# Sliding-window attention and the output block of a decoder layer in one program

## The chip, the core and the metric

The kernel runs on one core of a Trainium2 chip. The engines are TensorE (PE), VectorE (DVE), ScalarE (ACT), GpSimd (POOL) and SyncE (SP), which issues nearly all DMAs; each takes its instructions in its own order and they wait for each other through semaphores. The metric is the time of one execution on the device in microseconds. Three runs of the kernel before took 3630.38, 3635.97 and 3639.22 us; the median is 3635.97.

## The reference

The kernel computes one inference step of a 2-layer decoder trunk over 1024 prompt tokens and 8 sample tokens, in float32 (D = 1024). The part of a layer that matters here:

```
x += RMSNorm_post([A ; B] @ w_o)         # A: sliding window attention, 8 q heads, 2 kv heads, window 128, sinks
                                         # B: HGRN2 branch, 4 heads of 128 (computed in the stage ahead)
x += RMSNorm_post(CrossAttn(RMSNorm_pre(x), K/V of 256 memory tokens))

p = exp(s - m) / (sum(exp(s - m)) + exp(sink - m))    # the attention's softmax
mem_k, mem_v = RMSNorm(mem) @ w_xk, RMSNorm(mem) @ w_xv   # independent of x
q = RMSNorm_pre(x) @ w_xq
```

## The kernel before, in words

**Weights.** Every weight matrix is cut into slabs of 128 x 1024 which come from HBM in one stream, in the order of `weight_visits()`. A slab is loaded by SP into one of two raw buffers (`load_slabs`, L225), rounded by ACT to its high part (`split_hi`, L234), and its low part is the difference, made by POOL (`split_lo`, L242) or, for 13 slabs a layer that `LOW_ON_DVE` names, by VectorE (L251). A matmul with a slab is three matmuls (`mm3`, L257 to L259): high by high, high by low, low by high. Three slots hold split slabs. `FREE[m]` says how many visits of slabs must be over before slab m may take its slot, and `split_hi(act, fits_after(v))` splits all slabs whose slot is free once v visits are over; it stands at fixed places of ACT's program. The raw buffer of slab m is free when the low part of slab m - 2 is made.

**The window stage** (`stage_window`, L379). The attention of the 1024 tokens is done in 16 groups (8 blocks of 128 queries by two halves of the heads). Group g goes through scores (PE, L447), scaling, mask and maximum (DVE, `before`, L588 to L598), exponentials (ACT, `exps`, L526), sums and division (DVE, `after`, L603 to L606), turning the probabilities (PE, `turn`, L457), copying them out of PSUM (ACT, `copy`, L535), and the product with the values (PE, `values`, L470). PE does the scores three groups ahead. In each group PE also does one memory unit, a projection of 256 memory tokens with one slab (24 matmuls of 256 columns into PSUM bank 7), to keep it busy beside the softmax: 16 units, 8 for the values and 8 for the keys. DVE evacuates a unit (L611), and behind each two of the value units PE turns them (L494) and ACT copies them (L557). Attention outputs (L550, L580) and the rows of branch B (L569, L632) are split into high and low parts as input of the output projection.

**The output and query stage** (`stage_output_query`, L1288) is a program of its own: all engines meet at the boundary. Tokens are in three chunks of 384, 384 and 264 columns. The output projection has 24 units (slab k, chunk c) of 24 matmuls; each slab in turn serves chunks 0 and 1, and then the slabs are swept backwards for chunk 2. ACT squares and copies each result (L1478, L1481), DVE adds the squares (L1553). When a chunk's 8 units are done: mean (PE), root (ACT), reciprocal (L1565), normalisation (L1572), residual update (L1579), high part (ACT, L1494) and low part (DVE, L1589) of the input of the query projection, whose 24 units follow, and the squares for the next norm. The residual stream is reloaded from HBM at the beginning of the stage in one DMA of 4 MB (L1350), because the window stage works in its tile `xT`. The attention of the 8 sample tokens is done in small pieces between the output units.

## Time and profile before

| What | Value |
|---|---|
| median of three runs | 3635.97 us |
| the profiled execution | 3634.12 us, span 3632.3 us |
| PE busy | 3359.7 us, 92% of the span |
| DVE busy | 2360.1 us, 65% |
| ACT busy | 1193.9 us |
| POOL busy | 677.1 us |
| window stage and output stage, first layer | from about 421 to 778 us |
| the same, second layer | from about 2220 to 2577 us |

A busy PE is one that has matmuls in flight; what a change can win there is the idle time between them, and the stretches in which its clock is granted at half. Idle time of the other engines matters only where PE waits for them in the end.

### The profile page before, as it was taken

What the parts mean: (1) busy time and instruction counts of PE and PEld (TensorE: products, weight loads), DVE (VectorE), ACT (ScalarE), POOL (GpSimd) and SP (SyncE); (2) the same over time, 40 slices, a digit from 0 to 9 for tenths busy, and PEclk for the clock granted to TensorE, in tenths of its full rate; (3) what the DMA queues carried; (4) which work ended last, traced back from release to release, by engine and by line L of the source; (5) the groups of instructions that cost most, each with busy time, mean ns of one, the idle gap of its engine ahead of it and who ended that gap; (6) DMA issues with size and microseconds to landing.
All of it is one profiled execution on the core that took longest, in us unless ns stands there. A gap on an engine that the chain in (4) does not pass through costs nothing. (4 is left out here: it accounts for less than half of the span.)

```text
span 3632.3 us, 49879 instructions
## 1 busy us (share of the span) xinstructions
PE 3359.7 (92%) x20860; PEld 3139.7 (86%) x20860; DVE 2360.1 (65%) x3509; ACT 1193.9 (33%) x1849; POOL 677.1 (19%) x274
## 2 busy tenths in 40 slices
PE   6999789889999999999989997798899999999997
PEld 6999768778599999999879996698786999999996
DVE  6776781824276777767787777737334676776766
ACT  5342362424232222222344424533333322212222
POOL 1111132011132122121111111311122212122120
PEclk8999899999999999999999998999999999999998
DMA  4111223212421111111121122322033111111111
GB/s 163 42 42 63 69 82 117 76 47 76 174 68 47 42 53 44 44 47 42 56 75 40 48 65 67 105 105 70 30 130 143 56 41 53 41 47 47 41 53 54
DMA packets 67807, 245.74 MB, mean 68 GB/s; under 512 B 7936, under 2 KB 19456, under 8 KB 62208
## 3 DMA queue, kind: packets, MB, share of 16 engines
q1 hardware_dynamic: 67008, 242.32, 19.6%
q8 instruction: 165, 2.70, 0.3%
q14 instruction: 58, 0.48, 0.0%
q10 hardware_dynamic: 576, 0.24, 0.0%
HBM read 214.20 MB, written 23.04 MB: 65 GB/s over the span
## 5 line engine op out<-in xcount | busy, mean ns | idle before, releaser
L257 PE MATMUL ps<-hh,w_hi 128*128 128x344 f32 (+2 forms) x4320 | 1420.6, 329 | 112.2 <-issue 26.0
L259 PE MATMUL ps<-hh,w_lo 128*128 128x344 f32 (+2 forms) x4320 | 1392.8, 322 | 0.0
L258 PE MATMUL ps<-hl,w_hi 128*128 128x344 f32 (+2 forms) x4320 | 1392.4, 322 | 0.0
L242 POOL TENSOR_TENSOR w_lo<-w_raw,w_hi 128x1024 fp32r<-128x1024 f32 x270 | 676.9, 2509 | 2892.7 <-ACT w_hi L234 2892.7
L257 PEld LDWEIGHTS ps<-hh,w_hi 128*128 128x128 f32 x4320 | 823.8, 191 | 150.1 <-issue 94.0
L258 PEld LDWEIGHTS ps<-hl,w_hi 128*128 128x128 f32 x4320 | 823.9, 191 | 2.5 <-issue 0.2
L259 PEld LDWEIGHTS ps<-hh,w_lo 128*128 128x128 f32 x4320 | 823.1, 191 | 0.0
L2540 DVE TENSOR_TENSOR Y<-Y,ps 128x344 f32<-128x344 f32 x912 | 432.9, 513 | 156.1 <-PE ps L259 156.1
L234 ACT ACTIVATE w_hi<-w_raw 128x1024 fp32r<-128x1024 f32 x296 | 310.8, 1052 | 464.1 <-PE ps L259 397.0
L2336 ACT ACTIVATE f_c<-f_u,cT 128x1032 f32<-128x1032 f32 (+1 forms) x92 | 111.4, 1213 | 669.9 <-DVE f_u L2505 663.3
L259 PE MATMUL ps<-f_ghi,w_lo 128*128 128x344 f32 x960 | 307.8, 321 | 0.0
L257 PE MATMUL ps<-f_ghi,w_hi 128*128 128x344 f32 x960 | 306.2, 319 | 0.0
L258 PE MATMUL ps<-f_glo,w_hi 128*128 128x344 f32 x960 | 306.0, 319 | 0.0
L2513 DVE SCALAR_TENSOR_TENSOR f_c<-f_u,cT,f_c 128x1024 f32<-128x1024 f32 x172 | 225.2, 1309 | 98.8 <-ACT f_c L2336 95.8
L258 PEld LDWEIGHTS ps<-f_glo,w_hi 128*128 128x128 f32 x960 | 180.8, 188 | 0.0
L259 PEld LDWEIGHTS ps<-f_ghi,w_lo 128*128 128x128 f32 x960 | 180.2, 188 | 0.0
L257 PEld LDWEIGHTS ps<-f_ghi,w_hi 128*128 128x128 f32 x960 | 180.2, 188 | 0.0
L2505 DVE TENSOR_TENSOR f_u<-ps,rs 128x1032 f32<-128x1032 f32 x86 | 105.7, 1229 | 99.1 <-PE ps L259 98.8
L2515 DVE SCALAR_TENSOR_TENSOR f_c<-f_cache,cT,f_c 128x8 f32<-128x8 f32 x172 | 123.7, 719 | 6.2
L1553 DVE TENSOR_TENSOR oq_acc<-oq_acc,oq_sq 128x384 f32<-128x384 f32 (+1 forms) x84 | 43.3, 515 | 97.1 <-ACT oq_sq L1478 92.9
L1084 DVE TENSOR_TENSOR Y<-ps,rs 128x344 f32<-128x344 f32 x120 | 60.1, 509 | 53.5 <-PE ps L259 53.3
L2352 ACT ACTIVATE f_ghi<-f_c 128x1032 fp32r<-128x1032 f32 x42 | 44.9, 1068 | 149.3 <-DVE f_c L2521 149.3
(352 smaller groups left out, 3963.8 us busy)
## 6 DMA issues: line engine op xcount, KB each, us to landing
w_raw<-in_w_stream SPq DMA_DIRECT2D x296, 512.0 KB, 3.3
out_y_cols<-xT SPq DMA_DIRECT2D x9, 1376.0 KB, 6.3
xT<-out_y_cols SPq DMA_DIRECT2D x2, 4128.0 KB, 15.7
mem_keys<-in_cache_mem_k SPq DMA_DIRECT2D x8, 1024.0 KB, 4.8
mem_values<-in_cache_mem_k SPq DMA_DIRECT2D x8, 1024.0 KB, 5.0
mem_keys<-in_cache_mem_v SPq DMA_DIRECT2D x8, 1024.0 KB, 4.8
mem_values<-in_cache_mem_v SPq DMA_DIRECT2D x8, 1024.0 KB, 5.0
xT<-in_x_cols SPq DMA_DIRECT2D x1, 4128.0 KB, 14.9
```

The lines of the kernel that those rows point to most:

```text
L234: nc.scalar.activation(w_hi[:, SLOT[m], :], w_raw[:, m % RR, :], ACT.Copy).then_inc(hi_done, 1)
L242: nc.gpsimd.tensor_tensor(w_lo[:, SLOT[m], :], w_raw[:, m % RR, :], w_hi[:, SLOT[m], :].bitcast(F32), ALU.subtract).then_inc(lo_done["pool ...
L257: nc.tensor.matmul(out, whi, mhi, start=start, stop=False)
L258: nc.tensor.matmul(out, whi, mlo, start=False, stop=False)
L259: return nc.tensor.matmul(out, wlo, mhi, start=False, stop=stop)
L1084: nc.vector.tensor_tensor(dst[:, cols(c)], ps[:, u % 3, 0:CH], rs[:, cols(c)], ALU.mult)\
L2336: nc.scalar.activation(C[:, h, at], U[:, h, 2 + at.start:2 + at.stop], ACT.Identity, bias=cT[:, l, 3, col:col + 1], scale=cT[:, l, 2, col: ...
L2352: nc.scalar.activation(gh[:, j % 2, :], C[:, 1, :], ACT.Copy).then_inc(f_gh, 1)
L2505: nc.vector.tensor_tensor(tokens3(U[:, h, 2:2 + T]), ps[:, 3 * h:3 * h + 3, 0:CH], tokens3(rs[:]), ALU.mult).then_inc(f_up, 1)
L2513: dve_c(nc.vector.scalar_tensor_tensor(c[:, 0:SEQ], U[:, h, t:t + SEQ], w, c[:, 0:SEQ], ALU.mult, ALU.add))
L2515: dve_c(nc.vector.scalar_tensor_tensor(c[:, SEQ:T], ca[:, col, t, :], w, c[:, SEQ:T], ALU.mult, ALU.add))
L2540: nc.vector.tensor_tensor(y, y, b, ALU.add).then_inc(f_y, 1)
```

## The change: one program, two memory units a group, output units between the last groups

The two stages become `stage_window_output`, without a boundary. Groups 0 to 7 have two memory units each (one more ahead of the first turn, the others in front of and behind the turn), so that the 16 units are over with group 7. Groups 8 to 15 have units of the output projection in their place: one in each of groups 8 to 12 and two in each of the last three, 11 in all. For that the projection is ordered by chunks: all slabs for chunk 0, backwards for chunk 1, forwards again for chunk 2 (`weight_visits()` has a third sweep, and five more slabs a layer are loaded). Units 0 to 11 all use PSUM bank 7. The order of means and squares follows the chunks: chunk 0 is normalised beside the units of chunk 1, and so on. The reload of the residual stream is cut into three DMAs by chunks and is issued when the last values are done, since the window's tiles lie in the same memory; the tiles of the output block share memory with the memory tokens, so the sample caches are loaded behind the last memory unit.

```diff
     v += [(("wo", k, 0), S_WO + k) for k in range(KT)] + [(("wo", k, 1), S_WO + k) for k in reversed(range(KT))]
+    v += [(("wo", k, 2), S_WO + k) for k in range(KT)]
...
+                UNITS_OF = [[]] * 8 + [[0], [1], [2], [3], [4], [5, 6], [7, 8], [9, 10]]
+                MEANS = [("post", 0), ("post", 1), ("pre", 0), ("pre", 1), ("post", 2), ("pre", 2)]
...
# sync
+                        load_slabs(sp, LOAD_OF[VISIT[l, "wo", 4, 1]] + 1)
+                        sp.wait_ge(s["kv_out"], 32)
+                        sp.wait_ge(s["pv"], n)
+                        sp.wait_ge(dve_did, KEPT)
+                        for c in range(NCH):
+                            sp.dma_start(xT[:, :, cols(c)], io["y_cols"][:, :, cols(c)]).then_inc(x_in[c], 16)
+                        load_slabs(sp, fits_after(end) + RR)
...
# tensor
                         for g in range(n):
                             if g + 3 < n:
                                 scores(g + 3)
-                            if g in (2, 4, 6, 8):
-                                turn_values(g // 2 - 1)
-                            memory(g)
+                            if 1 <= g <= 4:
+                                turn_values(g - 1)
+                            if g < KT:
+                                memory(2 * g + 1)
+                            else:
+                                unit("wo", UNITS_OF[g][0])
                             if g + 1 < n:
                                 turn(g + 1)
+                            if g < KT - 1:
+                                memory(2 * g + 2)
+                            for u in UNITS_OF[g][1:]:
+                                unit("wo", u)
                             values(g)
+                            if g == n - 2:
+                                sample_scores()
+                        mean(0)
+                        unit("wo", 11)
+                        sample_rows()
+                        unit("wo", 12)
+                        sample_probs()
...
# scalar
                             if g + 2 < n:
                                 exps(g + 2)
+                            for u in UNITS_OF[g][:1]:
+                                evacuate(u)
                             if g + 1 < n:
                                 copy(g + 1)
-                            split_hi(act, fits_after(VISIT[l, "mem", g]))
+                            for u in UNITS_OF[g][1:]:
+                                evacuate(u)
+                            if g < KT:
+                                split_hi(act, fits_after(VISIT[l, "mem", min(2 * g + 1, N_MEMW - 1)]))
+                            else:
+                                split_hi(act, fits_after(visit("wo", UNITS_OF[g][-1]) + 1))
...
# vector
                         for g in range(n):
-                            if g:
-                                memory(g - 1)
+                            if g < KT:
+                                memory(2 * g)
                             if g + 2 < n:
                                 before(g + 2)
                             if g and g % 2 == 0:
                                 out_low(g // 2 - 1)
+                            if g < KT:
+                                memory(2 * g + 1)
                             if g + 1 < n:
                                 after(g + 1)
...
+                        normalise(0)
...
+                        residual(0, range(KT))
...
+                        low(0, range(4, KT))
...
+                        add_pre(0, range(4, KT))
                         low_slab(0)
-                        normalise(0)
+                        normalise(1)
                         add_post(17)
                         low_slab(1)
-                        residual(0, range(0, 4))
+                        residual(1, range(4))
```

**ACT, one group of the first half.** First the kernel before: exponentials (L526, L528), the copy of the turned probabilities (L535), and the high part of one slab (L234).

```order
L526 ACTIVATE xT,win_small<-xT,win_small 128x256 [waits w_negmax]
L526 ACTIVATE xT,win_small<-xT,win_small 128x256 [waits act_step] x3
L528 ACTIVATE win_small<-win_small 128x4 [waits act_step]
L535 ACTIVATE xT<-ps 128x1024 [waits w_pv,w_turned]
L234 ACTIVATE w_hi<-w_raw 128x1024 [waits w_used,raw_loaded1]
```

Then the kernel after, group 2: exponentials (L1355, L1357), the copy (L1364), the high parts of two slabs (L235), those of memory units 6 and 7, and the high part of a row of branch B (L1374).

```order
L1355 ACTIVATE xT,win_small<-xT,win_small 128x256 [waits w_negmax]
L1355 ACTIVATE xT,win_small<-xT,win_small 128x256 [waits act_step] x3
L1357 ACTIVATE win_small<-win_small 128x4 [waits act_step]
L1364 ACTIVATE xT<-ps 128x1024 [waits w_pv,w_turned]
L235 ACTIVATE w_hi<-w_raw 128x1024 [waits w_used,raw_loaded0]
L235 ACTIVATE w_hi<-w_raw 128x1024 [waits w_used,raw_loaded1]
L1374 ACTIVATE hh<-Y 128x384
```

Two high parts stand behind the copy where there was one; the first is that of unit 6, which PE does behind the turn of the same group.

**PE, around the turn of a group.** Before: the end of a memory unit, the turn (L457), the values of the group (L470).

```order
L258 MATMUL ps<-mem_lo,w_hi 128x256
L259 MATMUL ps<-mem_hi,w_lo 128x256
L457 MATMUL ps<-ident,xT 128x128 [waits w_turned_copied,w_probs]
L457 MATMUL ps<-ident,xT 128x128 x7
L470 MATMUL ps<-xT,rs 64x256 [waits w_turned_copied]
L470 MATMUL ps<-xT,rs 64x256 x3
```

After: the end of one memory unit, the turn (L1173), and the first matmuls of a second one, which wait for a low part (`lo_done`).

```order
L260 MATMUL ps<-mem_hi,w_lo 128x256
L1173 MATMUL ps<-ident,xT 128x128 [waits w_turned_copied,w_probs]
L1173 MATMUL ps<-ident,xT 128x128 x7
L258 MATMUL ps<-mem_hi,w_hi 128x256 [waits w_m_out,lo_done]
L259 MATMUL ps<-mem_lo,w_hi 128x256
L260 MATMUL ps<-mem_hi,w_lo 128x256
```

A memory unit stands between the turn and the values.

**SP, from the end of the window stage on.** Before: slab loads (L225), memory keys out (L429), the boundary (L416, L1342), the sample caches, the residual stream (L1350), slab loads for POOL's low parts.

```order
L225 DMA w_raw<-in_w_stream 128x1024 [waits lo_done] x7
L429 DMA out_mem_k<-mem_keys 128x2048 [waits w_m_out]
L416 UNCONDITIONAL_BRANCH [waits w_kv_out]
L1342 UNCONDITIONAL_BRANCH [waits barrier_Pool_Activation_PE_DVE_SP_release]
L1344 DMA ws_keys<-in_cache_win_k 128x1024
L1345 DMA ws_values<-in_cache_win_v 128x1024
L1346 DMA ws_sinks<-in_attn_sinks 64x1x1
L1350 DMA xT<-out_y_cols 128x8256 [waits ws_kept]
L225 DMA w_raw<-in_w_stream 128x1024 [waits lo_done] x5
```

After: there is no boundary; eight slab loads stand between the caches and the residual stream (L1144), which waits for the last values (`w_pv`), and six slab loads stand behind it.

```order
L226 DMA w_raw<-in_w_stream 128x1024 [waits lo_done] x7
L1133 DMA out_mem_k<-mem_keys 128x2048 [waits w_m_out]
L1135 DMA ws_keys<-in_cache_win_k 128x1024 [waits w_used]
L1136 DMA ws_values<-in_cache_win_v 128x1024
L1137 DMA ws_sinks<-in_attn_sinks 64x1x1
L226 DMA w_raw<-in_w_stream 128x1024 [waits lo_done] x8
L1144 DMA xT<-out_y_cols 128x8x384 [waits ws_vector,w_pv,w_kv_out]
L1144 DMA xT<-out_y_cols 128x8x384
L1144 DMA xT<-out_y_cols 128x8x264
L226 DMA w_raw<-in_w_stream 128x1024 [waits lo_done] x6
```

The reload has moved behind eight slab loads and a wait for the end of the attention; the slab loads for output units 12 and later stand behind it.

## Rows read from the trace of the kernel before

**Rows 1.** The waits of PE, 421 to 778 us: total us, times, longest.
```profile
PE ps L457 <- DVE xT L606: 18.9, 12, 7.3
PE ps L257 <- DVE w_lo L251: 12.8, 6, 5.3
...
PE ps L257 <- PEq L416: 7.5, 1, 7.5
```

**Rows 2.** Timeline of PE, single rows: start us, us, then idle before.
```profile
445.66 1.09 PE L457 MATMUL ps<-ident,xT 128*128 128x128 f32 x8
...
657.91 0.59 PE L257 MATMUL ps<-hh,w_hi 128*128 128x264 f32 x1 [5.34 <-DVE w_lo L251]
...
664.41 0.41 PE L257 MATMUL ps<-hh,w_hi 128*128 128x384 f32 x1 [0.85 <-ACT Y L1481]
```

**Rows 3.** Timeline of PE, 462 to 471 us.
```profile
463.27 0.66 PE L494 MATMUL ps<-ident,mem_keys 128*128 128x128 f32 x4
464.85 0.36 PE L257 MATMUL ps<-mem_hi,w_hi 128*128 128x256 f32 x1 [0.93 <-ACT mem_values L557]
...
467.77 1.04 PE L457 MATMUL ps<-ident,xT 128*128 128x128 f32 x8
468.74 1.08 PE L470 MATMUL ps<-xT,rs 128*64 128x256 f32 x8
469.75 1.14 PE L447 MATMUL ps<-xT,Y 64*128 64x256 f32 x8
```

**Rows 4.** Timeline of all engines, 496 to 504 us.
```profile
496.46 0.15 DVE L603 TENSOR_TENSOR win_small<-win_small 128x4 f32<-128x4 f32 x1
...
497.99 0.42 DVE L611 TENSOR_TENSOR mem_keys<-ps,mrs 128x256 f32<-128x256 f32 x1
...
498.13 1.09 PE L457 MATMUL ps<-ident,xT 128*128 128x128 f32 x8 [0.39 <-DVE xT L606]
...
500.18 1.05 ACT L234 ACTIVATE w_hi<-w_raw 128x1024 fp32r<-128x1024 f32 x1
...
501.31 2.41 POOL L242 TENSOR_TENSOR w_lo<-w_raw,w_hi 128x1024 fp32r<-128x1024 f32 x1 [5.78 <-ACT w_hi L234]
```

**Rows 5.** Timeline of ACT, two evictions of output units.
```profile
613.70 0.49 ACT L1478 ACTIVATE oq_sq<-ps 128x384 f32<-128x384 f32 x1 [3.33 <-PE ps L259]
...
617.91 0.49 ACT L1478 ACTIVATE oq_sq<-ps 128x384 f32<-128x384 f32 x1 [3.33 <-PE ps L259]
```

**Rows 6.** Timeline of VectorE, 612 to 660 us.
```profile
614.23 0.56 DVE L1553 TENSOR_TENSOR oq_acc<-oq_acc,oq_sq 128x384 f32<-128x384 f32 x1 [3.65 <-ACT oq_sq L1478]
...
633.33 2.55 DVE L1565 RECIPROCAL oq_rt<-oq_rt 128x384 f32<-128x384 f32 x1 [1.72 <-ACT oq_rt L1488]
635.92 1.23 DVE L251 TENSOR_TENSOR w_lo<-w_raw,w_hi 128x1024 fp32r<-128x1024 f32 x1
637.07 3.35 DVE L1572 TENSOR_TENSOR Y<-Y,oq_rt 128x3072 f32<-128x3072 f32 x1
...
641.94 2.20 DVE L1579 SCALAR_TENSOR_TENSOR xT<-Y,gT,xT 128x384 f32<-128x384 f32 x4
...
654.17 2.21 DVE L1589 SCALAR_TENSOR_TENSOR hl<-xT,gT,hh 128x384 fp32r<-128x384 f32 x4 [4.84 <-ACT hh L1494]
```

**Rows 7.** Timeline of ACT, 649 to 655 us.
```profile
650.00 4.14 ACT L1494 ACTIVATE hh<-xT,gT 128x384 fp32r<-128x384 f32 x8
```

**Rows 8.** DMA issues (us to landing); last, slab loads issued at 2 us.
```profile
w_raw<-in_w_stream SPq DMA_DIRECT2D x296, 512.0 KB, 3.3
...
xT<-out_y_cols SPq DMA_DIRECT2D x2, 4128.0 KB, 15.7
...
DMA to landing us min/median/max: 16.0/16.3/16.7
```

**Rows 9.** PE's granted clock (PEclk) in two stretches.
```profile
658.00:662.00 4.00, 4.00 (x18) 4.00 (x19) 3.80 (x7) 0.97 (x1) 0.00 (x0) 0.50 0.37 131
664.00:666.00 2.00, 1.59 (x9) 1.62 (x10) 1.98 (x3) 1.56 (x3) 0.00 (x0) 1.00 0.07 29
```

More of the change, by code:

```diff
@@ L1360, in _, with scores @@
                     def _(pe):
+                        def scores(g):
+                            if g >= 2:
+                                pe.wait_ge(s["scores_used"], g - 1)
+                            b, jp = divmod(g, 2)
+                            k0 = P * (b - 1) if b else 0
+                            sv = scores_of(g)
+                            for j in range(2):
+                                for kv in range(NKV):
+                                    rows = slice(HD * kv, HD * kv + HD)
+                                    last = nc.tensor.matmul(sv[:, 2 * kv + j, keys_of(g):], qT[rows, 2 * jp + j, P * b:P * b + P],
+                                                            kT[rows, k0:P * (b + 1)], start=True, stop=True)
+                            last.then_inc(s["scores"], 1)
@@ new lines, in turn @@
+                        def turn(g):
+                            pe.wait_ge(s["probs"], g + 1)
+                            if g:
+                                pe.wait_ge(s["turned_copied"], g)
+                            for half in halves_of(g):
+                                for h in range(4):
+                                    last = nc.tensor.transpose(ps[:, 4 + half, P * h:P * h + P],
+                                                               S[g % 3][:, 256 * h + P * half:256 * h + P * half + P], ident[:])
+                            last.then_inc(s["turned"], 1)
@@ new lines, in values @@
+                        def values(g):
+                            b, jp = divmod(g, 2)
+                            pe.wait_ge(s["turned_copied"], g + 1)
+                            if b and jp == 0:
+                                pe.wait_ge(s["out_used"], b)
+                            pt = PT[g % 2].rearrange("p (a h q) -> p a h q", a=2, h=4)
+                            hs = halves_of(g)
+                            for i, half in enumerate(hs):
+                                for kv in range(NKV):
+                                    last = nc.tensor.matmul(ps[HD * kv:HD * kv + HD, 6, 256 * jp:256 * jp + 256],
+                                                            vtok[:, b - 1 + half, HD * kv:HD * kv + HD],
+                                                            pt[:, half, 2 * kv:2 * kv + 2].rearrange("p h q -> p (h q)"),
+                                                            start=(i == 0), stop=(i == len(hs) - 1))
+                            last.then_inc(s["pv"], 1)
@@ L1447, in _ @@
[L1447 to L1457 removed]
+                        unit("xq", 0)
+                        mean(3)
@@ L1458, in _ @@
+                        unit("xq", 1)
+                        mean(4)
+                        for u in range(2, 9):
+                            unit("xq", u)
                         mean(5)
-                        for u in range(11, 24):
+                        for u in range(9, 24):
                             unit("xq", u)
@@ L1622, in _ @@
+                        out_low(NB - 1)
+                        dve.wait_ge(pe_did, ROWS)
                         sc = HD ** -0.5
```

781 lines of the change are left out of this document (367 added, 414 removed).

## The prediction

> **What bounds the kernel now.** The page's first part says PE busy 92% and no other engine over 65%, so I read PE's idle time stage by stage. The profiled execution took 3634.1 us with a span of 3632.3; I sum against the former, 1.9 us under the median of the runs (3636.0). Of the waits of PE in the first layer's window and output stages three concern this change [rows 1]: 18.9 us in which the turns (transposes of the probabilities) wait for VectorE, 12.8 us in which matmuls wait for a slab's low part made on VectorE, and 7.5 us at the boundary between the two programs. In this layer the third turn starts at 445.7 and the first query unit at 664.4 [rows 2]; the second layer repeats the pattern, and I count everything twice. So at most some 39 us of wait a layer can go, minus the 7.3 us of the first turn, which stays because the softmax of group 0 must be made either way. Everything else is how the new order feeds PE.
>
> The timeline of PE gives a group's pieces [rows 3]: a turn of values plus its eviction until PE may go on 1.58 (463.27 to 464.85), a memory unit 2.92, a turn of probabilities 0.97, values 1.01, and scores 1.1 with their tail. An output unit of 384 columns takes 4.21 (eviction to eviction, 613.70 to 617.91) [rows 5].
>
> **What the change does, in instructions.** All matmuls of the projections stay. Slab loads rise by 5 a layer, because the output projection sweeps its slabs three times, not twice; each is a load, 1.05 on ACT and 2.4 on POOL, beside units of 4.21, and costs nothing by itself. The boundary (7.5) goes, and with it the slow start of the first output units behind it.
>
> **Term 1, groups 0 to 7.** Two memory units a group, with the turn between them. The order of ACT shows both slabs of a group (g from 1 to 6) split behind that group's copy of the turned probabilities; the first of the two is the one that PE wants directly behind the same turn. Before, one slab was split there and it was used two groups later. So per group a chain is closed that was open: turn, copy, high part, low part, unit. From the start of the turn (498.13) to the end of the low part (501.31 + 2.41 = 503.72) it is 5.6 us, the high part (500.18) among it [rows 4]; 1.1 of it is the turn, so PE stands 4.5 us. Ahead of the turn, VectorE now evacuates the first unit before it divides the probabilities: 0.4 and 1.5 (496.46 to 497.99) plus hand-overs [rows 4], 2.05 us of wait, since the first unit ends only then. The period of groups 1 to 4 is values 1.0 + scores 1.1 + turned values 1.6 + unit 2.9 + wait 2.05 + turn 1.1 + wait 4.5 + unit 2.9 = 17.15; groups 5 and 6 have no turned values, 15.6. That is 6 periods, 99.8 us, in which 12 units are done.
>
> Clock: after an idle stretch of 5.34 us that ended at 657.9 [rows 2] PE's granted clock was 0.50 (1.2 GHz) to 662 and 1.00 (2.4 GHz) from 664 [rows 9]. Here PE does 1 us of work inside 7.6 us. I take 1.7 us lost in each of the six periods, 10 us; none (0) and every unit at half clock (17) are the ends. The Trainium skill, page "TensorE: Matmul & The Clock Gate", section "HAM oscillation — how this bites in real kernels", says that a loop whose waits interrupt the matmuls lets the clock fall again in every pass. By that rule the 10 us are due in full; by the shorter waits of this trace, behind which the clock mostly stayed at 1.00, the sum would be 10 us a layer less. I side with the rule because of the size of the wait.
>
> Position: before, the third turn starts at 445.7 [rows 2]; after, the third unit stands in front of it, so the unit that opens the periods ends near 448.5. Adding 99.8 + 10 gives 558.5, with 15 units done.
>
> **Term 2, groups 7 and 8.** Values and scores 2.1, unit 2.9, wait 2.05, turn 1.1, wait 4.5, first output unit 4.2 + 1.7 for the clock, turn and values 2.1: 579. ACT meanwhile stands for the second output slab, whose load SP issues behind the memory keys and the two window caches; it ends beside the first output unit, 0 to 6 us, I take 0.
>
> **Term 3, groups 9 to 15.** Four groups of 4.21 + 3.1 + 0.3 = 7.6, then three with two units each: 2 x 10.5, sample scores 1.2, and 9.5 to the end of output unit 10, where one bank makes the second unit wait 1.1 for the first's eviction. That is t = 641.4. The 0.3 is about what turns still wait for VectorE (0.39 in rows 4). ACT gets one eviction of two 0.49 pieces more in each of these groups [rows 5]; I take it that it still fits.
>
> **Term 4, the reload of the residual stream.** SP now issues it only when the last values are done and VectorE has kept its sample columns, about t + 1.6, and loads 47 and 48 of the slab stream behind it (slabs 3 and 2 of the second sweep); output unit 12 needs load 47, and ACT waits for both before it evicts the last attention output. At the kernel's start two slabs issued behind 1 MB and a 4 MB load of this size landed after 16.0 to 16.7 us, against 3.3 usual [rows 8]; the reload itself takes 15.7 behind 2 MB. Without the megabyte I take 13.9 us to slab 47. With two high parts (2.1), eviction (0.6) and its low part (0.7), unit 12 starts at t + 19 where it could at t + 5.8: 13 us. The ends: 3.3 us landing (no stall) and 16.7 (16 us).
>
> **Term 5, from there to the query units.** VectorE sets the end. From t + 19 to the sample shares 7.4 (small operations, two table loads of ACT between square root and exponential, exponential). Then up to the low part of load 56, the first query slab, VectorE does two normalisations of 5.95 (2.55 + 3.35), two residual updates and two low halves of 4.4 each (two rows of 2.2) [rows 6], one wait for ACT's high half, 4.15 [rows 7], a reciprocal 2.55, four additions of 0.56, five shorter ones of 0.4 for the last chunk, 14 of 0.57 for the next mean, 6 low parts of 1.2 [rows 6], sample pieces and hand-overs 3.2: 58.8. Before, the second half of this list ran beside query units. So the first query unit starts at t + 85.2 = 726.6 against 664.4: 62 us later. PE work in t to t + 85 is only 48.
>
> **Term 6, query units.** The waits for low parts there (12.8 [rows 1] less the 5.3 before 664 [rows 2]) and the slow stretches behind them go, as VectorE is ahead: -10 us.
>
> **Sum.** +52 us a layer, +104 in two: 3738 against 3634.
>
> **Rivals.**
> *Middle:* the clock stays up (-10), and slab 47 doesn't queue behind the reload (-10 of 13, since term 5's chain then starts earlier): +32 a layer, 3698. For it: several waits of 2 us left the clock at 1.00. Against: the 16 us of the start rows.
> *Faster:* the turn's wait is filled by the second unit and its slab is ready, because ACT's high part gets ahead of the turn. Then the boundary 7.5, 11.6 of turn waits, 5.3 of slab waits and 2.3 of slow start go and term 5's surplus is absorbed: -22 a layer or more, 3590. It decides if ACT's order lets a slab be split ahead of the copy; the printed order says it doesn't, so this is unlikely. That the merge is not what it says falls with the same print.
> *Worse:* PE is at 1.2 GHz for nearly all of groups 1 to 8, and the late ACT delays the exponentials, so that VectorE's chain of term 5 starts later and the sweeps wait for slabs one by one: +17 - 10 + 12 a layer more, 3776.
> *No change:* gains cancel, needs +52 to be wrong in terms 1 and 5 both.
>
> **Numbers.** Forecast 58%, middle 20%, worse 12%, faster 7%, no change 3%. Time 3738; a range of 3665 to 3785 holds the first two and most of the third. A comparison of this kernel tells 0.3% (11 us) from no change; so faster 0.07, same 0.03, slower 0.90.
>
> **What would show it.** In groups 1 to 6: PE's first matmul of every second memory unit waits about 4.5 us for POOL's low part; turns wait 2 us for VectorE behind an evacuation; period 17 to 19 us. One wait of ACT's high part for a load of over 8 us behind output unit 10, and PE idle some 13 us there. Low parts on VectorE released to PE one by one between 700 and 730 us. First query unit near 727. I am wrong if the period of groups 1 to 6 is under 12 us, or if the stretch from the end of unit 10 to the query units is under 65 us.

## The result, and the profile after

| | before | after |
|---|---|---|
| median of the runs | 3635.8 us (4 runs) | 3770.4 us (4 runs, 3765.5 to 3779.0) |
| ratio, 95% interval | | 1.037 (1.035 to 1.040) |
| span of the profiled execution | 3632.3 us | 3767.3 us |
| first layer: first memory unit / last values / first query unit / next stage's first matmul | 436.75 / 547.68 / 664.41 / 778.06 | 433.19 / 649.26 / 739.35 / 845.13 |

The change costs 134.6 us. In the profiled executions 67.1 of it arise in the first layer (845.13 less 778.06) and 68.4 in the second (2711.98 less 2576.48, less those 67.1). The last values mean something else in the two kernels: by then the kernel after has also done 11 output units. Before, the eleventh of them ended at about 609.3 (two units of 4.25 us behind the start at 600.78), 172.5 us behind the first memory unit; after, this takes 216.1. From there to the first query unit it was 55.1 us and is 90.1. The query part with the boundary behind it was 113.6 and is 105.8. All three stretches repeat in the second layer within 3 us.

The waits of PE in the kernel after, 421 to 850 us; columns as in [rows 1]:

```profile
PE ps L258 <- POOL w_lo L243: 27.9, 7, 4.5
PE ps L1173 <- DVE xT L1534: 21.6, 12, 2.5
PE ps L258 <- DVE hl L1508: 15.0, 1, 15.0
PE ps L258 <- DVE w_lo L252: 13.3, 6, 3.3
...
PE ps L258 <- DVE hl L1676: 6.7, 1, 6.7
...
PE ps L2046 <- PEq L1119: 4.4, 1, 4.4
```

Of [rows 1] the turns' wait has grown from 18.9 to 21.6 us, and the waits for VectorE's low parts are as long as before (12.8, now 13.3). The first and third line are new, 27.9 and 15.0 us. The fifth is new too and is the wait for the sample attention ahead of the first unit of chunk 2. The boundary between the two programs is gone, and the one behind the query units costs 4.4.

One period of the first half, all engines, kernel after (start us, us, then idle before; it answers to [rows 4]):

```profile
471.74 0.42 DVE L1539 TENSOR_TENSOR mem_keys<-ps,mrs 128x256 f32<-128x256 f32 x1 [2.05 <-PE ps L260]
...
472.48 1.23 DVE L1534 TENSOR_TENSOR xT<-xT,win_small 128x1024 f32<-128x1024 f32 x1
...
473.76 1.41 PE L1173 MATMUL ps<-ident,xT 128*128 128x128 f32 x8 [2.06 <-DVE xT L1534]
475.21 1.02 ACT L1364 ACTIVATE xT<-ps 128x1024 f32<-128x1024 f32 x1 [3.38 <-PE ps L1173]
476.13 1.99 ACT L235 ACTIVATE w_hi<-w_raw 128x1024 fp32r<-128x1024 f32 x2
477.25 4.68 POOL L243 TENSOR_TENSOR w_lo<-w_raw,w_hi 128x1024 fp32r<-128x1024 f32 x2 [13.78 <-ACT w_hi L235]
...
479.65 0.58 PE L258 MATMUL ps<-mem_hi,w_hi 128*128 128x256 f32 x1 [4.48 <-POOL w_lo L243]
```

This is the closed chain that the prediction read out of the printed order. DVE evacuates and then divides, and the turn waits 2.06 for it. Behind the turn stand the copy, the two high parts (the row of 1.99 holds both) and POOL's low parts (4.68 for both), and PE's next unit waits 4.48 for the first of them. Both waits repeat to 0.01 us in six groups.

The reload, queue of SP and then all engines, kernel after:

```profile
650.85 4.14 SPq L1144 DMA_DIRECT2D xT<-out_y_cols  x3
655.03 15.78 SPq L226 DMA_DIRECT2D w_raw<-in_w_stream  x3
```

```profile
666.98 1.06 ACT L235 ACTIVATE w_hi<-w_raw 128x1024 fp32r<-128x1024 f32 x1 [16.74 <-DMA w_raw<-in_w_stream]
668.12 4.68 POOL L243 TENSOR_TENSOR w_lo<-w_raw,w_hi 128x1024 fp32r<-128x1024 f32 x2 [28.82 <-ACT w_hi L235]
...
669.17 0.58 ACT L1369 ACTIVATE hh<-ps 128x512 fp32r<-128x512 f32 x1
...
669.78 0.69 DVE L1508 TENSOR_TENSOR hl<-ps,hh 128x512 fp32r<-128x512 f32 x1 [18.77 <-ACT hh L1369]
...
670.62 0.66 PE L258 MATMUL ps<-hh,w_hi 128*128 128x384 f32 x1 [14.97 <-DVE hl L1508]
```

PE had ended unit 11 at 655. The three reload DMAs are issued at 650.85, the two slab loads behind them from 655.03, and ACT waits 16.7 us for the first. Its eviction of the last attention output (L1369) stands behind both high parts. DVE's low part of it (L1508) and POOL's of slab 47 end together, and PE has stood for 15.0 us.

VectorE in the second half of that stretch, and the first query unit on PE, kernel after; it answers to [rows 6]:

```profile
710.37 3.36 DVE L1570 TENSOR_TENSOR Y<-Y,oq_rt 128x3072 f32<-128x3072 f32 x1
...
715.24 2.20 DVE L1577 SCALAR_TENSOR_TENSOR xT<-Y,gT,xT 128x384 f32<-128x384 f32 x4
...
724.01 1.22 DVE L252 TENSOR_TENSOR w_lo<-w_raw,w_hi 128x1024 fp32r<-128x1024 f32 x1
725.27 2.21 DVE L1587 SCALAR_TENSOR_TENSOR hl<-xT,gT,hh 128x384 fp32r<-128x384 f32 x4
727.39 2.42 DVE L1554 TENSOR_TENSOR oq_acc<-oq_acc,oq_sq 128x384 f32<-128x384 f32 x4
730.35 1.23 DVE L252 TENSOR_TENSOR w_lo<-w_raw,w_hi 128x1024 fp32r<-128x1024 f32 x1 [0.54 <-ACT w_hi L235]
```

```profile
739.35 0.42 PE L258 MATMUL ps<-hh,w_hi 128*128 128x384 f32 x1 [2.08 <-DVE w_lo L252]
```

Norm, residual, low halves and additions stand between the low parts, each with the durations of [rows 6], and PE's units 20 to 23 and the first query unit are released by those low parts one by one.

The clock; it answers to [rows 9]. In each row the first number behind the busy times is the mean granted clock. First the kernel before (0.94), then the kernel after (0.78 and 0.83):

```profile
450.00:560.00 110.00, 88.21 (x656) 71.00 (x656) 86.29 (x123) 67.60 (x151) 38.03 (x16) 0.94 0.29 94
```

```profile
450.00:560.00 110.00, 67.95 (x441) 58.23 (x442) 34.43 (x68) 37.98 (x82) 28.02 (x12) 0.78 0.20 67
650.00:740.00 90.00, 57.60 (x366) 54.15 (x363) 59.23 (x91) 43.07 (x81) 9.46 (x4) 0.83 0.33 113
```

At the end of each of the six waits of 4.48 us the clock is at 0.50, and in the first units of the next group it is at 1.00 again: 0.50 from 474.6 to 484.4 us, for instance, and 1.00 from 485.0 to 494.5.

### The profile page after: what moved, and what is told of

It is laid out like the page before. It is cut to its first block and busy times, and to the rows that moved or that the text cites. A ratio compares the mean times of both kernels' runs of the same rounds, so it can differ in the third digit from the quotient of the medians.

```text
span 3767.3 us, 49997 instructions
## 1 busy us (share of the span) xinstructions
PE 3394.8 (90%) x20860; PEld 3170.5 (84%) x20860; DVE 2341.9 (62%) x3517; ACT 1207.8 (32%) x1871; POOL 699.4 (19%) x284
## 5 line engine op out<-in xcount | busy, mean ns | idle before, releaser
L243 POOL TENSOR_TENSOR w_lo<-w_raw,w_hi 128x1024 fp32r<-128x1024 f32 x280 | 699.2, 2501 | 3005.4 <-ACT w_hi L235 3005.4
L235 ACT ACTIVATE w_hi<-w_raw 128x1024 fp32r<-128x1024 f32 x306 | 320.7, 1053 | 558.0 <-PE ps L260 426.4
L258 PE MATMUL ps<-mem_hi,w_hi 128*128 128x256 f32 x256 | 87.7, 342 | 72.2 <-POOL w_lo L243 53.8
L258 PEld LDWEIGHTS ps<-mem_hi,w_hi 128*128 128x128 f32 x256 | 60.4, 236 | 80.4 <-POOL w_lo L243 56.9
L1539 DVE TENSOR_TENSOR mem_keys<-ps,mrs 128x256 f32<-128x256 f32 x32 | 13.6, 425 | 170.1 <-PE ps L260 170.1
```

The lines of the kernel that those rows point to most:

```text
L235: nc.scalar.activation(w_hi[:, SLOT[m], :], w_raw[:, m % RR, :], ACT.Copy).then_inc(hi_done, 1)
L243: nc.gpsimd.tensor_tensor(w_lo[:, SLOT[m], :], w_raw[:, m % RR, :], w_hi[:, SLOT[m], :].bitcast(F32), ALU.subtract).then_inc(lo_done["pool ...
L258: nc.tensor.matmul(out, whi, mhi, start=start, stop=False)
```

## The experiments

Each kernel is the kernel after with the edit shown. Stretches are of the first layer: W from the first memory unit to the last values (with output unit 10 done), V from there to the first query unit, Q from there to the next stage. The times are medians, the stretches those of one profiled execution each.

| kernel | us | W | V | Q |
|---|---|---|---|---|
| after | 3770.4 | 216.1 | 90.1 | 105.8 |
| split early | 3742.1 | 199.4 | 90.5 | 105.8 |
| divide first | 3750.1 | 206.9 | 90.2 | 107.4 |
| slabs first | 3755.1 | 215.8 | 82.4 | 106.8 |
| low parts on POOL | 3766.6 | 216.8 | 94.7 | 101.1 |
| window fixes | 3663.6 | 164.1 | 89.1 | 106.8 |
| window fixes without divide first | 3692.9 | 177.5 | 89.3 | 107.6 |
| reload fixes | 3738.0 | 216.4 | 74.4 | 106.5 |
| both fixes | 3630.7 | 162.2 | 74.3 | 106.4 |
| less work on VectorE | 3757.1 | 216.9 | 83.1 | 107.3 |
| both, early mean | 3623.3 | 162.6 | 70.3 | 106.6 |
| both, early mean and sample | 3622.7 | 162.7 | 69.2 | 107.0 |

The kernel before ran beside all of these, 3633.5 to 3634.4 us. The table shows which stretch an edit acts on: none reaches into the next by more than some 2 us, except that of the low parts.

**Split early.** The high part of the slab that PE wants behind the turn is made ahead of the copy.

```diff
                             if g + 2 < n:
                                 exps(g + 2)
+                            if g < KT:
+                                split_hi(act, fits_after(VISIT[l, "mem", 2 * g]))
```

> Edit: in groups 0 to 7 the high part of the slab of memory unit 2g+2 is made before the copy of the turned probabilities, not behind it; all else as in the kernel after (3770.4 us). Theory: the closed chain turn, copy, high part, low part, unit costs 6 x 4.48 us of wait and some 11 us of half clock a layer, both read in the trace after. Both go: -38 a layer, 3694; PE has no wait for POOL's low part in groups 1 to 6 and the period falls from 18 to about 12. Rival A: the waits go but the clock falls anyway, because the 2 us waits of the turns remain: -27 a layer, 3716. Rival B: something else takes the place (the load of the slab, or VectorE's chain): less than -15 a layer, over 3740.

Measured: 3742.1 us, -28.3 or some 14 a layer: over 3740, as rival B said, and far from the theory's -38 a layer. (W of the first layer alone is shorter by 16.7.) The group of the first half in which the turn waits longest, ACT, POOL, DVE and PE in this kernel:

```profile
484.06 1.04 ACT L235 ACTIVATE w_hi<-w_raw 128x1024 fp32r<-128x1024 f32 x1
...
485.18 2.34 POOL L243 TENSOR_TENSOR w_lo<-w_raw,w_hi 128x1024 fp32r<-128x1024 f32 x1 [9.35 <-ACT w_hi L235]
485.27 3.33 DVE L1536 TENSOR_TENSOR xT<-xT,win_small 128x1024 f32<-128x1024 f32 x1
```

```profile
488.65 0.48 PE L1173 MATMUL ps<-ident,xT 128*128 128x128 f32 x1 [4.16 <-DVE xT L1536]
```

The high part now comes behind the exponentials, so POOL's low part starts at 485.18, just as DVE divides. The division takes 3.33 us where the row of the period above has 1.23, and the turn waits 4.16. In the other groups the slab is still 1.1 to 3.4 us late. The 3.4 is the slab of unit 10, whose load SP issues behind a store; ACT waits 3.08 us for that load. The chain was opened, but not far enough: the late load is one that rival B named. That POOL and VectorE hold each other up is a cost that none of the readings had.

**Divide first.** VectorE's two steps ahead of the turn change places.

```diff
-                            if g < KT:
-                                memory(2 * g + 1)
                             if g + 1 < n:
                                 after(g + 1)
+                            if g < KT:
+                                memory(2 * g + 1)
```

> Edit: VectorE divides the probabilities of group g+1 before it evacuates memory unit 2g+1; all else as after. Theory: the 2.06 us that PE waits ahead of each of eight turns is only this order, since VectorE stands idle for 2.05 us ahead of the evacuation: -16.5 a layer, 3737. The wait of 4.48 behind the turn stays. Rival: the gain ahead of the turn comes back behind it, since the next unit then waits for the evacuation or for the slab longer: 0 to -4 a layer, 3762 to 3770.

Measured: 3750.1 us, -20.3; W shorter by 9.2. The turns' wait fell by 14.8 us a layer (21.6 to 6.8), as the theory said, and some 6 came back. PE, one period of this kernel:

```profile
453.97 1.04 PE L1173 MATMUL ps<-ident,xT 128*128 128x128 f32 x8
459.49 0.58 PE L258 MATMUL ps<-mem_hi,w_hi 128*128 128x256 f32 x1 [4.48 <-POOL w_lo L243]
...
464.56 0.41 PE L260 MATMUL ps<-mem_hi,w_lo 128*128 128x256 f32 x1
464.90 0.69 PE L1186 MATMUL ps<-xT,rs 128*64 128x256 f32 x2
```

The turn follows at once, PE stands 4.48 us as before, and the unit behind it takes 5.41 us (459.49 to 464.90), all its matmuls at 0.41. So do four more of the six units (the sixth took 4.80). In the kernel after only two took 5.3 to 5.4 us; the other four took 4.3 to 4.4 (461.20 to 465.54 is one), with the second half of their matmuls at 0.28. So the wait was removed and the clock rose later: 28.1 us for the six units became 31.9. The rest of what came back is 2.5 us more wait for POOL.

**Slabs first.** One line of SP; loads 47 and 48 go ahead of the reload.

```diff
-                        load_slabs(sp, LOAD_OF[VISIT[l, "wo", 4, 1]] + 1)
+                        load_slabs(sp, LOAD_OF[VISIT[l, "wo", 2, 1]] + 1)
```

> Edit: SP issues the loads 47 and 48 (slabs for output units 12 and 13) before it waits for the last values and issues the reload of the residual stream; all else as after. Theory: PE's 15.0 us behind unit 11 are the queue of loads 47 and 48 behind the reload's 4 MB; ACT then also evicts the last attention output 15 us earlier and VectorE's chain starts that much earlier: the first query unit comes 15 us earlier, -15 a layer, 3740. A wait of about 7 us appears ahead of unit 14, whose slab (49) now queues behind the reload, and costs nothing more, since VectorE sets the end. Rival A: the wait moves to slab 49 whole and counts, or the residual update must wait for its reload: -5 a layer, 3760. Rival B: the order of ACT (high parts ahead of the eviction) is the cause: 0, 3770.

Measured: 3755.1 us, -15.3; V shorter by 7.7. Between theory and rival A. PE's start of unit 12, ACT's high part and the samples' exponential, and PE's next wait in this kernel:

```profile
654.65 0.23 PE L1272 MATMUL ps<-ones,ws_prod 64*32 64x1 f32 x4
654.81 0.44 PE L258 MATMUL ps<-hh,w_hi 128*128 128x384 f32 x1
```

```profile
666.18 1.06 ACT L235 ACTIVATE w_hi<-w_raw 128x1024 fp32r<-128x1024 f32 x1 [10.65 <-DMA w_raw<-in_w_stream]
...
668.54 0.40 ACT L1458 ACTIVATE ws_rows<-ws_rows,ws_stat 64x129 f32<-64x129 f32 x1
```

```profile
670.50 0.37 PE L1278 MATMUL ps<-ident,ws_rows 64*128 64x64 f32 x1 [11.24 <-DVE ws_new L1660]
```

Unit 12 starts at once: the wait of 15.0 was the queue, and rival B falls. But slab 49 now lands behind the reload, ACT waits 10.65 us for it, and the samples' exponential stands behind that high part. PE's wait reappears as 11.24 us for the sample shares.

**Low parts on POOL.**

```diff
-LOW_ON_DVE = [m for m in range(len(LOADS)) for l in range(DEPTH)
-              if VISIT[l, "wo", HR - 1, 2] < LOAD_OF.index(m) < VISIT[l, "xq", KT - 1, 1]]
+LOW_ON_DVE = []
```

> Edit: the 13 low parts a layer that VectorE makes are made by POOL as all others; all else as after. Theory: VectorE's list sets the time from the sample shares to the first query unit, and 7 low parts of 1.22 us go from it: -9 a layer, 3752, and the waits of PE for VectorE's low parts go (13.3 us in the first layer). Rival A: POOL's low parts beside VectorE's work hold VectorE up (in the trace after the first normalisation took 4.40 us beside one, the second 3.36 without): the gain is eaten, within 4 us a layer of 0, 3762 to 3778. Rival B: PE then waits 2.4 us for POOL where it waited 1.2 for VectorE: +10 a layer, 3790.

Measured: 3766.6 us, -3.8, with runs that overlap those of the kernel after: rival A in the time, and rival B in part of the trace, since V grew by 4.6 and Q shrank by 4.7. VectorE in this kernel:

```profile
712.55 4.99 DVE L1569 TENSOR_TENSOR Y<-Y,oq_rt 128x3072 f32<-128x3072 f32 x1
...
722.46 4.29 DVE L1576 SCALAR_TENSOR_TENSOR xT<-Y,gT,xT 128x384 f32<-128x384 f32 x4
```

The second normalisation, 3.36 us after, takes 4.99 beside POOL's low parts, and four rows of residual update take 4.29 for 2.20. PE waited 58.5 us for POOL's low parts in 12 waits. One of them, 15.0, is the old wait ahead of unit 12; a new one of 10.9 stands ahead of an output unit of chunk 2. Relieving VectorE by giving POOL the work gives nothing here.

**Window fixes.** The high part at the head of ACT's group; divide first; and two loads earlier.

```diff
+                            if g < KT:
+                                split_hi(act, fits_after(VISIT[l, "mem", 2 * g]))
                             if g and g % 2 == 0:
                                 out_high(g // 2 - 1)
...
-                        load_slabs(sp, LOAD_OF[VISIT[l, "mem", KT + 2]])
+                        load_slabs(sp, LOAD_OF[VISIT[l, "mem", KT + 4]])
...
-                        load_slabs(sp, LOAD_OF[VISIT[l, "wo", 1, 0]])
+                        load_slabs(sp, LOAD_OF[VISIT[l, "wo", 2, 0]])
```

> Edits in the window part only: the high part of the slab of memory unit 2g+2 is made at the head of ACT's group g, VectorE divides before it evacuates unit 2g+1, and SP issues the loads of memory slabs 10, 11 and of the second output slab ahead of the stores they stood behind. Theory: both waits of a group were order alone; the first two single edits got 17 and 9 us a layer by the end of output unit 10, because with one wait left the clock still fell. With both gone the period falls from 18 to about 12, the clock stays at 1.00, and unit 10 ends 35 us earlier: 3700. Rival: VectorE and POOL hold each other up (after the first edit one division beside a POOL low part took 3.33 us for 1.23, and one low part 3.06 for 2.34), so that a period with two low parts stays at 14 to 15: -22 a layer, 3726.

Measured: 3663.6 us, -106.9, half as much again as the theory said; W shorter by 52.0. The two single edits had given 28.3 and 20.3, but this kernel is not their sum: it has the earlier loads as well, and its high part stands at the head of ACT's group, not behind the exponentials. What each of these two gives was not run apart. The 15th memory unit is done 78.5 us behind the first one (124.6 in the kernel after), so 46 of the 52 us come from the first seven groups. The granted clock of the first half in this kernel (last but two), and then without divide first:

```profile
450.00:510.00 60.00, 51.84 (x409) 44.21 (x409) 35.72 (x60) 34.54 (x72) 27.06 (x12) 1.00 0.34 115
```

```profile
450.00:510.00 60.00, 47.38 (x349) 40.80 (x349) 29.20 (x53) 29.67 (x63) 22.56 (x11) 0.94 0.29 97
```

**Window fixes without divide first.** The edit left out is "divide first".

> The window fixes without one of them: the high part at the head of ACT's group and the earlier loads, but VectorE still evacuates memory unit 2g+1 before it divides. It takes the clock apart from the waits. With all window fixes 3663.6 us. Theory: a wait of 2.06 us ahead of each of eight turns comes back, and by itself doesn't pull the clock down (before, such waits left it at 1.00): +16.5 a layer, 3697. Rival: every group again has a pause and PE's clock falls in it, as after the first single edit, where the granted clock from 450 to 560 was 0.88 with waits of 2.06 and 1 to 3: a further 1.5 us a group for the slower matmuls, +27 a layer or more, over 3715.

Measured: 3692.9 us. Divide first is worth 29.3 us here against 20.3 alone; the theory said 33 and the rival over 51. The waits came back: seven of 2.06 us and one of 1.52, not eight of 2.06. The clock was 0.94 and fell behind three of the seven, for some 3.4 us each time, for instance:

```profile
516.40:519.40 3.00, 3.00 (x16) 3.00 (x16) 0.00 (x0) 2.29 (x3) 1.58 (x1) 0.51 0.00 0
```

The units behind these three took 4.25, 3.89 and 4.53 us, three others 3.02. So the expectation's remark that such waits left the clock at 1.00 before is not quite right either: of the kernel before's five waits of 1.2 to 2.0 us in this part, one (1.96, ahead of the turn at 513.04) has a stretch at 0.51 behind it. The rows at hand say: with 4.48 us of wait the clock fell each time, with 2.06 three times of seven, and in the kernel with all window fixes, whose waits there are at most 1.74 us, not at all from 450 to 560 us. The large effect is what the high part at the head of the group and the earlier loads do together: 3770.4 to 3692.9.

**Reload fixes.** Slabs first, and:

```diff
                         for c in range(NCH):
                             sp.dma_start(xT[:, :, cols(c)], ...)
+                            if c < 2:
+                                load_slabs(sp, LOAD_OF[VISIT[l, "wo", 1 - c, 1]] + 1)
...
                         evacuate(11)
-                        split_hi(act, fits_after(visit("wo", 11) + 1))
                         act.wait_ge(dve_did, NEG)
...
+                        split_hi(act, fits_after(visit("wo", 11) + 1))
                         evacuate(12)
```

> Edits behind the window only: loads 47 and 48 are issued ahead of the reload, loads 49 and 50 between its three chunks, and ACT makes the sample exponentials ahead of the high part of slab 49. Theory: with the loads 47 and 48 alone first, the 15 us wait ahead of unit 12 turned into 11.2 us ahead of the sample shares, whose exponential stood behind slab 49's high part and so behind the whole reload. Now neither is left: the stretch from the end of unit 10 to the first query unit falls from 90 to about 74, and the time to 3738. Rival: chunk 0 of the reload, now sharing the queue with slabs, lands late and the residual update waits: 82 us and 3755 as with the loads alone.

Measured: 3738.0 us, and V 74.4, both as the theory said. Neither the wait ahead of unit 12 nor that ahead of the shares is left. The one for the sample attention, ahead of the first unit of chunk 2, has grown from 6.7 to 8.5 us.

**Both fixes.**

> All edits of the window fixes and the reload fixes together. Theory: the two stretches add up, since one ends where the other begins: -35 and -16 a layer, 3668, still slower than before (3634) by what VectorE's list costs behind the window. Rival: the earlier end of the window meets something that was ready in time before (the loads of the slabs, branch B's rows): less than the sum by over 10 us.

Measured: 3630.7 us (10 runs), ratio to before 0.999 (0.998 to 1.000). It adds up: -106.9 and -32.4 alone, -139.7 together. The 3668 of the expectation was low on the window fixes' gain, for which it took 35 us a layer where 52 were measured.

**Less work on VectorE.**

```diff
-                            nc.vector.tensor_tensor(Y[:, :, cols(c)], Y[:, :, cols(c)], over_heads(r, KT), ALU.mult)\
+                            ks = KT if c == 2 else 1
+                            nc.vector.tensor_tensor(Y[:, 0:ks, cols(c)], Y[:, 0:ks, cols(c)], over_heads(r, ks), ALU.mult)\
...
-                            for k in ks:
+                            for k in (ks if c != 1 else ks[-1:]):
```

> Leaves out part of the computation: the normalisation's product is done for one of eight rows in chunks 0 and 1, and the residual update of chunk 1 for the last row of each half only; else as after. VectorE has some 10 us less to do between the sample shares and the first query unit (4.40 to 0.5, 3.36 to 0.5, 4.4 to 1.1). Theory: VectorE's list sets the time there: -9 to -10 a layer, 3751, and the stretch from unit 10's end to the first query unit falls from 90 to 80. Rival: the chain goes through ACT's high parts, roots and the slab slots, and VectorE's work is only what fills it: under -3 a layer, over 3764.

Measured: 3757.1 us, -13.4; V shorter by 7.0. Of 10 us of VectorE's work a layer 7 show. Neither the theory (9 to 10) nor the rival (under 3). VectorE sets most of V, not all: PE's wait for the sample attention fell from 6.7 to 3.3 us. Where the other 3 us stay, at ACT's high parts or at a slab's slot, is not shown.

**Both, early mean.** Chunk 0's mean and root move into the window, and its normalisation into group 15 of VectorE.

```diff
                             if g == n - 2:
                                 sample_scores()
-                        mean(0)
+                                mean(0)
...
+                            if g == n - 1:
+                                normalise(0)
                             for u in UNITS_OF[g]:
```

> All edits of both fixes (3630.7), and the mean, root and normalisation of chunk 0 are done in group 15 of the window, where VectorE has little to do, and not behind the sample shares. Theory: VectorE's list behind the shares is 7.1 us shorter (2.54 and 4.61 in the trace with both fixes), and of such work some two thirds showed in the time when 10 us of it were left out (6.7 of 10): -5 a layer, 3621. Rival: the residual update then waits for chunk 0 of the reload, or ACT's order sets the end: 0 to -2 a layer, 3627 to 3631.

Measured: 3623.3 us, ratio to before 0.997 (0.996 to 0.998): the first of these that is faster than before, by 10.2 us or 0.3%, little but outside the interval of no change. V fell to 70.3.

**Both, early mean and sample.** In addition the sample attention's low part goes ahead of chunk 0's low halves, and `high` releases VectorE after four rows.

```diff
                         add_post(13)
-                        low(0, range(4))
                         dve.wait_ge(pe_did, VALUES)
                         nc.vector.tensor_tensor(so[:], ps[:, 2, 0:32], t1[:], ALU.add).then_inc(dve_did, 1)
-                        low(0, range(4, KT))
+                        residual(0, range(4, KT))
                         dve.wait_ge(act_did, OUT_HIGH)
...
                         add_post(14)
+                        low(0, range(4))
+                        low(0, range(4, KT))
```

> As the kernel with the early mean, and the low part of the sample attention is made ahead of chunk 0's low halves (PE waited 8.1 us for it ahead of unit 16), with ACT's high part in two halves so that VectorE's low half starts 2 us earlier. Theory: VectorE loses less idle time (3.63 us beside ACT's high part) and PE's clock stays up across unit 16: -3 to -5 a layer under the early mean alone, 3613, faster than before (3634.4) by 0.6%. Rival: PE merely waits later, for VectorE's low parts of units 19 to 23 and the first query slab, and only 1 us a layer is won: 3619.

Measured: 3622.7 us, ratio 0.997 (0.996 to 0.999): no gain over the kernel above that could be told, which is what the rival said (3619) more nearly than the theory (3613). The wait of 4.9 us for the sample attention is gone, and PE waits 4.4 us for an addition of squares ahead of the next mean, which is new.

## Why the prediction was right, and by how much it was off

The forecast was 3738 in a range of 3665 to 3785; measured 3770.4, slower as said, 32 above the forecast and inside the range. The steps that it named are in the trace: both waits of a group, the fall of the clock behind the longer one, the queue behind the reload, and VectorE's list. Its terms, in the first layer:

| step | forecast | measured |
|---|---|---|
| term 1: wait ahead of the turn, behind it | 2.05, 4.5 | 2.06, 4.48 |
| term 1: clock, six units | 10 | 10.0 (28.1 less six times 3.02) |
| term 1: 15 units done at | 558.5 | 557.9 |
| term 2: values 8 done at | 579 | 579.6 |
| term 3: output unit 10 done at (t) | 641.4 | 649.3 |
| term 4: unit 12 starts at, after a wait of | t + 19, 13 | t + 21.3, 15.0 |
| term 5: shares, first query unit | t + 26.4, t + 85.2 | t + 28.8, t + 90.0 |
| term 6: query units | -10 | -3.7 (105.1 to 101.4) |
| boundary behind them | 0 | -4.2 (8.6 to 4.4) |

The forecast was low by 15 us a layer: 0.6 in terms 1 and 2, 7.3 in term 3, 2.3 in term 4, 2.5 in term 5 and 2.1 in term 6 with the boundary behind it. (The working has slips of at most 0.2 us, such as 5.95 for 2.55 + 3.35; they don't matter.)

**Two agreements are partly luck.** The 10 us of the clock was a choice between 0 and 17; the rows behind it did not give 1.7 us a period, and the six units lost between 1.3 and 2.4. Term 2 ended within 1 us because two errors cancelled. The first output unit took 4.5 us where 5.9 was summed; and the turn behind it waited 2.53 us, which the prediction put at nothing. It had seen the cause, the load of the second output slab: ACT waited 4.42 us for it, evicted an attention output only then, and VectorE, which had stood 6.16 us for that, divided late.

**Term 3 was the mis-sized one.** The prediction gave turns 0.3 us of wait, from one row of the kernel before, and the bank's wait to the last group only. The trace after has turn waits of 0.63, 1.33 and 1.21 us in groups 9 to 15, waits of 0.99, 0.18 and 1.05 for the one bank's eviction (each pair of units has one), 1.95 us for the sample scores where 1.2 was taken, and a unit behind those scores that took 6.0 us (637.82 to 643.83) instead of 4.2, its clock having fallen (0.56 from 638 to 640). The other units took 4.3 to 4.6 where 4.21 was taken, some 1.8 us in all. Against what was summed for them, these come to 7 of the 7.3 us. Part of the turn waits is VectorE beside POOL:

```profile
580.85 3.42 DVE L1534 TENSOR_TENSOR xT<-xT,win_small 128x1024 f32<-128x1024 f32 x1
```

```profile
580.78 2.41 POOL L243 TENSOR_TENSOR w_lo<-w_raw,w_hi 128x1024 fp32r<-128x1024 f32 x1 [4.72 <-ACT w_hi L235]
```

The same division, 1.23 us in the period above, takes 3.42 when it starts behind a low part of POOL, and the subtraction behind it (L1544) 3.00 where it takes 0.83 in the next groups. The turn right behind this division did not wait; VectorE had no idle time from there to the next division, and that one's turn, at 593.17, waited 0.63. What the other two turn waits come from is not shown. The Trainium skill, page "SBUF — State Buffer", section "SBUF: two separate sides", has a rule for this: the two engines share one port pair, which is locked for a whole instruction, and a VectorE operation with two SBUF inputs is held back by a GpSimd operation that reads SBUF. The rows agree as far as they go: the division (two SBUF inputs) is stretched, by up to the length of one low part; the scaling with the mask (one input in PSUM) and the maximum (one input) are not. They averaged 1.216 and 1.220 us over 14 each, and one maximum, at 588.84, lay wholly beside a low part of POOL and took 1.22. The prediction took its durations from rows that were not stretched.

**Term 1 was right in its parts, and the experiments bear out its worth.** The waits and the clock of the term as summed (4.5 and 2.05 in six groups, and 10) are 49 us; the window fixes took 46 out of the part up to the 15th unit, where some turn waits (1.74 at most) stayed. The periods of the six groups were 17.2 to 19.9 us, for 17 to 19 forecast. The first two single edits show why a part came out smaller alone: with one wait left the granted clock from 450 to 560 us stayed at 0.88 and 0.81, and what was gained ahead of a wait was partly given back behind it.

The prediction took the clock of this term by the rule of the page "TensorE: Matmul & The Clock Gate", section "HAM oscillation — how this bites in real kernels", of the Trainium skill. The trace agrees: 10.0 us of slower units at six waits of 4.5 us, a granted clock of 0.78, and 1.00 with the window fixes.

**Term 4 was the queue.** Slabs first removed the wait ahead of unit 12 alone; that the same queue would then stop slab 49, and with it the sample shares, took a second edit. Taken whole, the reload fixes gave 16.2 us a layer, 1.2 more than the wait of 15.0. The prediction's price of 13 was low because slab 47 landed some 16.1 us behind the reload's issue (ACT's high part at t + 17.7, the issue at t + 1.5), near the upper end that [rows 8] gave and not the 13.9 taken.

**Term 5 is the one that the edits here took back least.** With both fixes V is still 74.3 us where the kernel before needed 55.1, 19 us a layer more; the early mean takes 4 of them, and leaving out 10 us of work on VectorE shortens V by 7. That the rest comes from the new order itself (both chunks' norm, residual and low halves stand ahead of the first query unit) fits this and the list in the prediction, but it is argued and not shown. The both-fixes kernel is level with before since these 19 us are made up for: in the first layer by 10.3 in W (162.2 against 172.5), 7.2 in Q, and in the profiled executions a first memory unit that starts 5.6 us earlier.

**Term 6** was too large: one wait of 3.3 us for a low part is left in the query units and one of 2.2 for a root is new, with slower matmuls behind both. A boundary 4.2 us shorter, which the prediction had not counted, made up for part of it.

The rival "Faster" named the right lever, but its condition, that ACT's order lets the slab be split ahead of the turn, did not hold in the kernel after, as the prediction read from the print. With that order changed, and with "divide first", the earlier loads and the reload fixes, the merged kernel comes to 3630.7. The 3590 missed the 19 us of V in each layer. The rival "Worse" (3776) was nearest in time, by other causes: the exponentials were not what held up VectorE (in group 8 it was ACT's wait for a load, 2.53 us of PE's time), and the clock of groups 1 to 6 was low behind each long wait, not nearly throughout.

What stays open: what the earlier loads and the high part at the head of ACT's group give apart, and how much of V's 19 us is VectorE's order and how much ACT's; no kernel here moved chunk 1's work behind the first query units, as the kernel before had it.

## What to carry to other kernels

When a change puts more work of one engine between two waits, follow each operand of the added work back through the other engines' printed order: the step that makes it ready must stand ahead of the wait that the work is meant to fill, on every engine of the chain. Price repeated waits together with the clock behind them, and remove them together: here two edits gave 28 and 20 us alone, and a kernel with both (one of them carried further, and with two loads issued earlier) gave 107. A load queued behind a bulk transfer stops the engine that needs it, and everything that stands behind in that engine's order; when the load is moved ahead, look for the next load in the same queue.

## What the runs showed of the hardware that was not expected

VectorE's operations with two inputs in SBUF took up to one low part longer beside POOL: 1.23 us became 3.42 and 3.33, 0.15 became 1.35, and, with both fixes, a normalisation of 3.36 took 4.61 and eight rows of residual update 6.43 for 4.32:

```profile
605.81 4.61 DVE L1574 TENSOR_TENSOR Y<-Y,oq_rt 128x3072 f32<-128x3072 f32 x1
...
611.51 6.43 DVE L1581 SCALAR_TENSOR_TENSOR xT<-Y,gT,xT 128x384 f32<-128x384 f32 x8
```

It works the other way as well: a low part that started beside such an operation took 3.36 us for 2.34 in the kernel after (583.15), and two took 3.06 in the split-early kernel. Moving 13 low parts a layer from VectorE to POOL gave -3.8 us in all.

Taking out a wait ahead of another wait delayed PE's return to the full clock behind it: without the 2.06 us ahead of the turn, five of the six units behind the 4.48 us took 5.4 us; with them, two did and four took 4.3 to 4.4.
